# Merge in column thirds over one ring of eight banks, and the sample tile's last projection in four column strips

### Which function is being tuned?

```python
# per layer: x (B,T,2048); h @ w_in gives z (10368 columns), the last 4096 are the merge gates
h = rmsnorm(x, norm_g)
z = h @ w_in
z_sh, z_rg, z_lx, z_lg, z_m = z[..., :o1], z[..., o1:o2], z[..., o2:o3], z[..., o3:o4], z[..., o4:]
...
o_r = y.reshape(B, T, C).astype(dt) * jax.nn.silu(z_rg)      # RWKV-7 branch, C = 1024
y_r = o_r @ w_out_rwkv                                        # 1024 x 2048
...
o_g = hseq.astype(dt) * jax.nn.silu(z_lg)                     # RG-LRU branch, width 1024
y_g = o_g @ w_out_lru                                         # 1024 x 2048

m_r, m_g = z_m[..., :D_MODEL], z_m[..., D_MODEL:]
merged = jax.nn.sigmoid(m_r) * y_r + jax.nn.sigmoid(m_g) * y_g
out = x + merged @ w_out                                      # 2048 x 2048
...
y_prompt = rmsnorm(xp, final_norm_g)
y_sample = rmsnorm(xs, final_norm_g)
```

### What was edited?

The 1040 columns of the merge are cut in three nearly equal parts, 347, 347 and 346, instead of 512, 512 and 16. The number of matmuls, weight loads, sigmoids and VectorE operations stays the same; the second part begins at an odd column (347). The merge's banks and those of the transposes come from one ring of all eight. In the output projection the sample tile's four groups, 512 output channels each, are interleaved: for each of the 16 blocks of `MT`, four matmuls write partitions 0, 32, 64 and 96 upward of one bank, so that each uses 32 columns of the array. VectorE reads the four strips from this bank after all of them are done. The other eight tiles are unchanged.

```diff
--- before.py
+++ after.py
@@ -27,10 +27,11 @@
 
 FULL = [False, False, True, True]
 SAMP = [False, False, False, True]
-RINGS = {"z": [0, 1], "m": [3, 4], "p": [2, 5, 6], "c": [7], "mz": [0, 1, 2], "my": [4, 5, 6], "ms": [3, 7]}
+RINGS = {"z": [0, 1], "m": [3, 4], "p": [2, 5, 6], "c": [7], "mg": [0, 1, 2, 3, 4, 5, 6, 7]}
 NW = 6
 NWO = 11
 TILES = [8, 0, 1, 2, 3, 4, 5, 6, 7]
+THIRDS = [slice(0, 347), slice(347, 694), slice(694, 2 * PT + NS)]
 
 
 def unit(n):
@@ -84,14 +85,13 @@
         k = st[0]
         self.num[st] = self.count[k] = self.count.get(k, -1) + 1
         if k in ("mz", "my"):
-            self.take(st, k, 2)
-            self.take(st, "ms")
+            self.take(st, "mg", 3)
             if k == "mz":
                 self.use(st, 49 + st[2] * 16 + st[1], st)
         elif k == "ot":
-            self.take(st, "ms")
+            self.take(st, "mg")
         elif k == "fo":
-            for cg in range(4):
+            for cg in range(1 if st[1] == 8 else 4):
                 self.fix(st, self.num[st] % 2 * 4 + cg)
         self.steps.append(st)
         for x in self.order.values():
@@ -593,7 +593,7 @@
     at[0] = 0
     MT = carve(16 * (2 * PT + NS) * 2, BF16).rearrange("p (j c) -> p j c", j=16)
     WOB = [[blocks(2048, 8, 128) for _ in range(2)] for _ in range(2)]
-    GT = [[carve(PT * 4) for _ in range(2)] + [carve(NS * 4)] for _ in range(2)]
+    GT = [[carve(347 * 4)[:, 0:c.stop - c.start] for c in THIRDS] for _ in range(2)]
     STG = [carve(PT * 4) for _ in range(2)]
     JUNK = [WOB[q // 2][q % 2].rearrange("p a b -> p (a b)").bitcast(F32) for q in range(4)]
     WOUT = [carve(D * 2, BF16) for _ in range(NWO)]
@@ -874,11 +874,11 @@
             pe.wait_ge(s("wb%d" % (kb % NW)), 16 * (kb // NW + 1))
             return wslot(kb)
 
-        def samples(key, i, wt, rhs, kcs=16):
+        def samples(key, i, wt, rhs):
             pe.wait_ge(*room(key, i))
-            for kc in range(kcs):
+            for kc in range(16):
                 x = pe.matmul(ps(key, i)[:, 0:NS], lhsT=wt[:, kc, :], rhs=rhs[:, kc, 2 * PT:2 * PT + NS], start=(kc == 0),
-                              stop=(kc == kcs - 1))
+                              stop=(kc == 15))
             x.then_inc(fill(key, i), 1)
 
         def head_sums(key, p, src, mat):
@@ -1149,24 +1149,22 @@
                         m += 1
             elif k == "mz":
                 wt = ready(st)
-                for h in range(2):
+                for h, c in enumerate(THIRDS):
                     pe.wait_ge(*room(st, h))
                     for kc in range(16):
-                        i = pe.matmul(ps(st, h)[:, 0:PT], lhsT=wt[:, kc, :], rhs=hTB[:, kc, cols(h)], start=(kc == 0),
-                                      stop=(kc == 15))
+                        i = pe.matmul(ps(st, h)[:, 0:c.stop - c.start], lhsT=wt[:, kc, :], rhs=hTB[:, kc, c],
+                                      start=(kc == 0), stop=(kc == 15))
                     i.then_inc(fill(st, h), 1)
-                samples(st, 2, wt, hTB)
             elif k == "my":
                 j, i2 = st[1:]
                 src, wt = (ORT, OGT)[i2], WOB[j % 2][i2]
                 pe.wait_ge(s("ab%d%d" % (j % 2, i2)), 16 * (j // 2 + 1))
-                for h in range(2):
+                for h, c in enumerate(THIRDS):
                     pe.wait_ge(*room(st, h))
                     for kc in range(8):
-                        i = pe.matmul(ps(st, h)[:, 0:PT], lhsT=wt[:, kc, :], rhs=src[:, kc, cols(h)], start=(kc == 0),
-                                      stop=(kc == 7))
+                        i = pe.matmul(ps(st, h)[:, 0:c.stop - c.start], lhsT=wt[:, kc, :], rhs=src[:, kc, c],
+                                      start=(kc == 0), stop=(kc == 7))
                     i.then_inc(fill(st, h), 1)
-                samples(st, 2, wt, src, kcs=8)
             elif k == "ot":
                 pe.wait_ge(*room(st))
                 for q, (src, m) in enumerate(OT[st[1]]):
@@ -1178,12 +1176,22 @@
                 if num(*st) == 0:
                     pe.wait_ge(s("mt"), 48)
                     pe.wait_ge(s("ld_wo"), 16 * NWO)
+                if t == 8:
+                    pe.wait_ge(*room(st))
+                    for j in range(16):
+                        kb = len(plan.blocks) + j - NWO
+                        if j >= NWO:
+                            pe.wait_ge(s("wb%d" % (kb % NW)), 16 * (kb // NW + 1))
+                        w = WOUT[j] if j < NWO else wslot(kb)[:].rearrange("p a b -> p (a b)")
+                        for cg in range(4):
+                            i = pe.matmul(ps(st)[cg * 32:cg * 32 + NS, 0:512], lhsT=MT[:, j, t * 128:t * 128 + NS],
+                                          rhs=w[:, cg * 512:(cg + 1) * 512], start=(j == 0), stop=(j == 15))
+                    i.then_inc(fill(st), 1)
+                    continue
                 for cg in range(4):
                     pe.wait_ge(*room(st, cg))
                     for j in range(16):
                         kb = len(plan.blocks) + j - NWO
-                        if j >= NWO and cg == 0 and num(*st) == 0:
-                            pe.wait_ge(s("wb%d" % (kb % NW)), 16 * (kb // NW + 1))
                         w = WOUT[j] if j < NWO else wslot(kb)[:].rearrange("p a b -> p (a b)")
                         i = pe.matmul(ps(st, cg)[0:m, 0:512], lhsT=MT[:, j, t * 128:t * 128 + m],
                                       rhs=w[:, cg * 512:(cg + 1) * 512], start=(j == 0), stop=(j == 15))
@@ -1433,17 +1441,21 @@
                 x.then_inc(s("sg"), 1)
             elif k == "mz":
                 j, i2 = st[1:]
-                for h in range(3):
-                    w = PT if h < 2 else NS
+                for h, c in enumerate(THIRDS):
                     act.wait_ge(*filled(st, h))
                     if j:
                         act.wait_ge(s("mt"), 3 * (j - 1) + h + 1)
-                    act.activation(out=GT[i2][h], in_=ps(st, h)[:, 0:w], func=AF.Sigmoid).then_inc(empty(st, h), 1)
+                    act.activation(out=GT[i2][h], in_=ps(st, h)[:, 0:c.stop - c.start], func=AF.Sigmoid).then_inc(empty(st, h), 1)
             elif k == "fo":
                 i = num(*st)
                 m = 128 if st[1] < 8 else NS
                 for cg in range(4):
-                    act.wait_ge(*emptied(st, cg))
+                    if m == 128:
+                        act.wait_ge(*emptied(st, cg))
+                    elif cg < 3:
+                        act.wait_ge(s("fa"), cg + 1)
+                    else:
+                        act.wait_ge(*emptied(st))
                     x = act.activation(out=JUNK[cg][0:m, :], in_=OUTB[i % 3][0:m, cg * 512:(cg + 1) * 512], func=AF.Square,
                                        accum_out=ssq[0:m, i % 2 * 4 + cg:i % 2 * 4 + cg + 1])
                 x.then_inc(s("fs"), 1)
@@ -1812,11 +1824,10 @@
                     s("og"), 1)
             elif k == "my":
                 j, i2 = st[1:]
-                for h in range(3):
-                    w, c = (PT, cols(h)) if h < 2 else (NS, slice(2 * PT, 2 * PT + NS))
+                for h, c in enumerate(THIRDS):
                     dve.wait_ge(*filled(st, h))
                     dve.wait_ge(*emptied(("mz", j, i2), h))
-                    dve.tensor_tensor(out=GT[i2][h], in0=ps(st, h)[:, 0:w], in1=GT[i2][h], op=ALU.mult).then_inc(
+                    dve.tensor_tensor(out=GT[i2][h], in0=ps(st, h)[:, 0:c.stop - c.start], in1=GT[i2][h], op=ALU.mult).then_inc(
                         empty(st, h), 1)
                     if i2:
                         dve.wait_ge(*emptied(("my", j, 0), h))
@@ -1841,9 +1852,13 @@
                 dve.wait_ge(s("ld_ob%d" % (i % 3)), 16 * (i // 3 + 1))
                 for cg in range(4):
                     c = slice(cg * 512, (cg + 1) * 512)
-                    dve.wait_ge(*filled(st, cg))
-                    dve.tensor_tensor(out=o[0:m, c], in0=ps(st, cg)[0:m, 0:512], in1=o[0:m, c], op=ALU.add).then_inc(
-                        empty(st, cg), 1)
+                    if m == 128:
+                        dve.wait_ge(*filled(st, cg))
+                        x, done = ps(st, cg)[0:m, 0:512], empty(st, cg)
+                    else:
+                        dve.wait_ge(*filled(st))
+                        x, done = ps(st)[cg * 32:cg * 32 + NS, 0:512], empty(st) if cg == 3 else s("fa")
+                    dve.tensor_tensor(out=o[0:m, c], in0=x, in1=o[0:m, c], op=ALU.add).then_inc(done, 1)
                 dve.wait_ge(s("fs"), i + 1)
                 dve.tensor_reduce(out=tq1[0:m, i % 2:i % 2 + 1], in_=ssq[0:m, i % 2 * 4:i % 2 * 4 + 4], axis=AX.X,
                                   op=ALU.add).then_inc(s("fq"), 1)
```

### What does the profiler show before the change?

One profiled execution on the slowest core, in us unless ns is written; L12 is line 12 of the kernel. 1 busy time (PEld: TensorE's weight loads), 2 busy tenths in 40 slices (PEclk: granted clock), 3 DMA queues, 4 the chain that ended last, 5 costly groups with the idle time before them and its releaser, 6 DMA issues.

```text
span 2067.7 us, 60813 instructions; the slowest of 8 cores (2046.5 to 2067.7 us)
## 1 busy us (share of the span) xinstructions
PE 1732.4 (84%) x22959; PEld 937.5 (45%) x22959; DVE 1217.3 (59%) x2516; ACT 1056.5 (51%) x1979; POOL 167.4 (8%) x213
## 2 busy tenths in 40 slices
PE   2588889688788898888888788887776999999998
PEld 1244545454445454444444444444443444444443
DVE  2265877587667679687776868595753122222233
ACT  3567777877775676565646465755541111110122
POOL 1000000000000002010110101010211111110000
PEclk9688899899899999999998989998867999999999
DMA  9113210311022021304031312222214656554342
GB/s 204 61 33 89 58 23 13 96 33 23 13 53 33 13 43 22 64 13 73 12 63 23 52 33 43 43 39 36 37 29 76 96 98 97 95 84 69 99 162 105
DMA packets 65860, 121.49 MB, mean 59 GB/s; under 512 B 39973, under 2 KB 40206, under 8 KB 62302
## 3 DMA queue, kind: packets, MB, share of 16 engines
q0 software_dynamic: 24512, 72.91, 21.9%
q1 hardware_dynamic: 41070, 44.70, 7.2%
HBM read 177.10 MB, written 13.47 MB: 92 GB/s over the span
## 4 chain that ended last, share of the span: by engine, by line
PE 53%; DVE 19%; issue 14%; ACT 10%; DMA 2%; DVEq 1%; ACTq 0%; POOL 0%; SPq 0%; POOLq 0%
PE pb L950 11%; PE pb L1155 11%; PE pb L1188 6%; PE pb L1166 5%; PE pb L887 4%; DVE s_ARENA L1653 2%; PE pb L1033 2%; DMA s_ARENA<-xprev 2%; DVE s_ARENA L1763 2%; PE pb L1013 1%; PE pb L880 1%; PE pb L1039 1%; DVE s_ARENA L1791 1%; PE pb L1052 1%; ACT s_ARENA L1218 1%
## 5 line engine op out<-in xcount | busy, mean ns | idle before, releaser
L950 PE MATMUL pb<-s_hTB,s_WB 128*128 128x512 bf16 x1536 | 394.7, 391 | 2.1 <-ACT s_ARENA L1386 1.8
L1155 PE MATMUL pb<-s_hTB,s_WB 128*128 128x512 bf16 x1024 | 227.8, 381 | 5.7 <-DVEq L1504 5.7
L1819 DVE TENSOR_TENSOR s_ARENA<-pb,s_ARENA 128x512 f32<-128x512 f32 (+1 forms) x96 | 48.3, 517 | 274.9 <-PE pb L1166 274.9
L950 PE MATMUL pb<-s_HA,s_WB 128*128 128x512 bf16 x768 | 209.7, 403 | 0.1
L950 PEld LDWEIGHTS pb<-s_hTB,s_WB 128*128 128x128 bf16 x1536 | 131.1, 99 | 147.0 <-issue 25.8
L1441 ACT ACTIVATE s_ARENA<-pb 128x512 f32<-128x512 f32 (+1 forms) x96 | 40.6, 457 | 304.1 <-PE pb L1155 304.1
L686 POOL DMA_DIRECT2D s_WB<-w_in x106 | 57.2, 540 | 1351.1 <-PE pb L880 746.2
L1155 PEld LDWEIGHTS pb<-s_hTB,s_WB 128*128 128x128 bf16 x1024 | 99.1, 98 | 120.8 <-issue 7.9
L1316 ACT CAST s_ARENA<-pb 128x512 bf16<-128x512 f32 x192 | 110.2, 579 | 84.3 <-PE pb L1034 83.9
L1653 DVE CAST s_ARENA<-pb 128x512 bf16<-128x512 f32 x160 | 109.8, 686 | 72.8 <-PE pb L1052 72.2
L1033 PE MATMUL pb<-s_ARENA 64*64 64x128 bf16 x1536 | 108.1, 236 | 51.9 <-DVE s_ARENA L1653 29.9
(11 more groups left out here) (257 smaller groups left out, 3572.5 us busy)
## 6 DMA issues: line engine op xcount, KB each, us to landing
s_WB<-w_in POOLq DMA_DIRECT2D x106, 512.0 KB, 5.4
s_ARENA<-xprev SPq DMA_DIRECT2D x8, 1024.0 KB, 11.6
s_ARENA<-xown SPq DMA_DIRECT2D x8, 1024.0 KB, 5.5
s_hTB<-xown SPq DMA_DIRECT2D x8, 1024.0 KB, 5.7
yp<-s_hTB SPq DMA_DIRECT2D x16, 512.0 KB, 2.6
s_ARENA<-wout POOLq DMA_DIRECT2D x11, 512.0 KB, 6.1
s_ARENA<-swkv SPq DMA_DIRECT2D x8, 512.0 KB, 4.8
o_wkvs<-s_ARENA SPq DMA_DIRECT2D x8, 512.0 KB, 4.0
```

Source lines behind the costliest of these rows:

```text
L950: i = pe.matmul(ps(key)[:, 0:PT], lhsT=wt[:, kc, :], rhs=HT[p // 2][:, kc, cols(p)], start=(kc == 0), stop=(kc == 15))
L1155: i = pe.matmul(ps(st, h)[:, 0:PT], lhsT=wt[:, kc, :], rhs=hTB[:, kc, cols(h)], start=(kc == 0), stop=(kc == 15))
```

### How fast was the old version?

| what | value |
|---|---|
| time, median of 3 | 2062.75 us (2062.74 to 2168.37) |
| the profiled execution's own time; its span | 2068.86 us; 2067.7 us |
| spans of the eight cores in it | 2046.5 to 2067.7 us |
| busy: TensorE, VectorE, ScalarE | 84%, 59%, 51% of the span |
| merge | 1573.85 us to about 1932 us |
| output projection | 1934.18 us to 2059 us |
| 1600 to 1700 us: TensorE, VectorE, ScalarE busy | 100.00, 20.21, 12.02 us, granted clock 1.00 |
| 1950 to 2000 us: TensorE, VectorE, ScalarE busy | 50.00, 19.70, 13.38 us, granted clock 1.00 |

### What did the forecast say?

TensorE was taken to bound the merge and output projection. From 2062.75 us, 12 us came off for the thirds and 10 us for the strips, giving 2041 us; 8 in 10 between 2036 and 2053, within 2% at 0.96.

### Faster or slower?

The edit saved 1.1% of the run time.

The kernel took 2042.94 us (median of 4), the kernel before 2065.43 us (median of 4 beside it); ratio 0.9888, 95% interval 0.9856 to 0.9921. The ratio stands for some 23 us, 1.1%. One run of each kernel was slow (2133.66 and 2168.37 us) and is left out of the ratio; the medians without it are 2041.62 and 2062.75 us.

A forecast was written before the change was run, and what follows sets the result against it.

The forecast's parts named there:

- Step 1: Merge and output projection: TensorE hardly ever waits, VectorE and ScalarE are mostly idle, so shortening TensorE's stream shortens the kernel.
- Step 2: Merge: 347-column matmuls take about 147 ns; a gate projection takes 7.05 us, 0.26 us less, a branch projection gains 0.13 us.
- Step 3: Sample tile of the last projection: four strips run at once, leaving 16 steps of 216 ns, 3.5 us, 10.4 us less.
- Step 4: Last projection: adds still wait for the input row load; TensorE fills four other banks for 13.9 us, so no delay passes on.
- Step 5: Merge: each of eight banks comes back later than it is needed; no size given.
- The way to the slower side: Odd start column and loads stretch 2304 merge matmuls by 15 ns, strips run one after another: 35 us lost, 12 won, 2086 us.
- The 12: Merge: us saved by cutting the columns in thirds, over 32 gate and 32 branch projections.
- the 10: Last projection: us saved by running the sample tile's four strips at once, 10.4 before rounding.

### Why was the prediction right?

The forecast was 2041 us, in a range of 2036 to 2053, and less than 2% of change. Measured were 2042.94 us against 2065.43 us before (medians of four; without the longest of each four, 2041.62 and 2062.75 us) and a ratio of 0.9888 (0.9856 to 0.9921).

The main cause. TensorE's stream of matmuls sets the end from the start of the merge on, and the change shortens it in two places: the merge by 11.6 us (360.3 to 348.7), and the sample tile's projection by 10.35 us (13.91 to 3.56 us on TensorE). Together that is 22.0 us, where the ratio stands for 23 us (16 to 30 by its interval). With only the thirds in place (old rings of banks, old projection) the ratio to the kernel before was 0.9936 (0.9913 to 0.9959), with only the strips 0.9943 (0.9923 to 0.9963).

Step 1, TensorE's stream is the path in the merge and the last projection, as VectorE and ScalarE are mostly idle there: held. In both profiles the chain goes through its matmuls from the merge to the last tile with no wait for a bank; the one wait is for VectorE's last blocks of `MT`, between the merge and the projection (1.75 us before, 1.24 after). From the projection's start to the last tile's last add it was 124.7 us before the change, 114.35 us with the strips alone, and 114.35 us with both parts.

Step 2, a matmul of 347 columns costs 147 ns, a gate projection 7.05 us instead of 7.31, and a branch projection gains half as much: held, with the gain a little oversized. It measured 147.5 ns and 7.08 us, so each gate projection gives back 0.23 us and not 0.26. What the thirds remove was not the unevenness. The 16-column matmul cost 24.7 ns where its columns alone are 6.7 ns at 2.4 GHz, and one of 32 columns (parts of 504, 504 and 32) costs 24.6 ns as well. Parts of 488, 488 and 64 columns, which are uneven too, ran as fast as the even thirds: 7.05 us for a gate projection. The cause is a floor of about 25 ns under each matmul with its weight load, and 768 matmuls of 16 columns lay below it: 768 * (24.7 - 6.7 - 2.7) ns = 11.8 us, where 2.7 ns is what every matmul costs beyond its columns (216.1 - 512 / 2.4). The merge's matmuls gave back 11.1 us of that; the other 0.7 are 0.3 ns for each of its 2304 matmuls, which cost that much more in thirds than by this price; why stays open. The other 0.5 of the merge's 11.6 us is the shorter wait for VectorE's last blocks, which the prediction didn't have: it said that even thirds cost VectorE nothing, and they gained a little. The Trainium skill, "TensorE: Matmul & The Clock Gate", section "Back-to-back issue gap", gives for the gap of isolated matmuls the rule N / 2.4 + 2.5 ns, with about 60 cycles (25 ns) for 1 to 64 columns. The traces agree at 512 columns (216 ns), at 347 (147.5 ns) and at 32 (24.6 ns); at 64 columns the 28.9 ns that parts of 488, 488 and 64 leave lie by the formula (29.2) and not at the floor. The same section's sustained figure for pairs of load and matmul, about 131 ns for 512 columns, isn't what this kernel shows: 512 such pairs took 110.63 us, 216 ns each.

Step 3, four strips of the array run at once: held, and it was the least certain step. It was argued from 64*64 tiles that overlap but use different rows of the array, which strips share; nothing measured before the run showed that strips overlap. 64 matmuls took 3.56 us of TensorE where 3.5 had been forecast. With the same interleaved order, but all of them through the same columns of the array, they took 14.0 us: the separate strips are the cause, not the order or the repeated stationary block. With separate strips done in turn they took 11.35 us: strips alone are not enough, the neighbours in the program must lie in different strips. The Trainium skill, "TensorEngine Tiling (Array Packing)", section "Theoretical Speedup", gives up to four times for 32 columns or fewer; here it was 13.91 / 3.56 = 3.9 times.

Step 4, the late input rows, which VectorE's first add waits for, cost nothing, because TensorE has four other banks to fill meanwhile: held. The add ran 7.25 us into the stage (9.5 before), and TensorE took 110.63 us for the other 512 matmuls, 216 ns each, as it does without a wait.

Step 5, the banks. The prediction said that each of the eight banks comes back later than it is needed. As it stands that is wrong, since TensorE would then wait, and it doesn't fit the prediction's own sum, which has no wait in it. The trace shows none in the merge, and neither did the thirds with the old rings of three, three and two banks, which ran at the same 14.16 us for two gate projections and 7.08 us for two branch projections. The ring of eight is part of the change and not of its gain.

The way to the slower side, 15 ns more for each matmul of the merge from the odd start column and the loads, and strips that run one after another, did not come about: a matmul of 347 columns costs at most half a nanosecond more than its price (147.5 ns against 144.6 + 2.7 = 147.3), and the strips overlap.

The sum was 2062.75 - 12 - 10 = 2041 us. The 12 measured 11.6 (11.1 of matmuls and 0.5 of the wait), the 10 measured 10.35. Before rounding the prediction's own steps make 12.5 and 10.4 us, 0.9 more than the 22 that it took off; that the 22 fit to a tenth is luck of the rounding, and that the time fits to a us is luck too, as runs of one kernel lie some us apart (2038.54 to 2044.27 us after the change).

### What carries over to other kernels?

Where TensorE is the path, count the matmuls that move few columns: with 16 or 32 of them each costs some 25 ns, so enlarge a small remainder at the cost of the wide groups. Parts of 64 columns were wide enough here, and an even split isn't needed. A tile with few output rows (16 here) and the full depth can run its column groups in four strips of the array at once, if the program interleaves them; the win is the tile's time times three quarters, so it pays once per such tile and not more. What such matmuls cost now can be read from the starts of two neighbouring groups in the timeline before anything is built.

### What did the runs show of the hardware?

Matmuls of different column strips can start out of program order. With the four strips of the sample tile done one after another, 16 matmuls each, the second strip's first matmul started at 1925.92 us, before three matmuls of the first strip (1926.13 to 1926.56 us) that precede it in the program, and four pairs overlapped at each change of strip; the 64 matmuls took 11.35 us, where in program order it would be 13.3. The Trainium skill, "TensorE: Matmul & The Clock Gate", Part 3, "The mechanism", states that matmuls start and end in program order; this trace shows otherwise for starts in different strips, and the trace decides. Its advice to put a single semaphore increment on the last matmul rests on the order of the ends, which the profile only models, so no run here tests that.

Interleaving four accumulation groups in four banks through the same strip cost 14.0 us for 64 matmuls, 219 ns each, against 217 ns with one bank at a time (13.91 us); what the 2 ns are stays open.
